# A 64-row turn of the expert activation is widened to 128 rows, and the slot choice to 128 output rows, on one core

**Profiler page.** How to read it: one execution, slowest core, us unless ns; L and a number is a source line. 1 busy time by engine, 2 the same in 40 slices (tenths; PEclk the granted TensorE clock), 3 DMA queues, 4 the chain that set the end, 5 groups by cost and what they waited for, 6 DMA issues and landing times.

```text
span 1504.4 us, 20955 instructions
## 1 busy us (share of the span) xinstructions
PE 1451.0 (96%) x6750; PEld 1126.0 (75%) x6750; DVE 1322.6 (88%) x1741; ACT 1010.7 (67%) x1358; POOL 12.1 (1%) x23
## 2 busy tenths in 40 slices
PE   8999999999799999999999999989999999999998
PEld 8998786577677777777777777667777777777775
DVE  4798989964899999999999977689999999999995
ACT  5443444153687878886887866488887787887783
POOL 0000100000000000000000000000000000000000
PEclk9999999999999999999999999989999999999999
DMA  8974543444499999999999993279999999999994
GB/s 219 361 243 147 168 141 104 139 149 171 174 342 410 409 384 386 406 407 368 403 409 371 407 403 150 71 256 391 408 402 362 404 409 387 390 401 375 406 409 196
DMA packets 159756, 471.55 MB, mean 313 GB/s; under 512 B 20922, under 2 KB 40844, under 8 KB 159284
## 3 DMA queue, kind: packets, MB, share of 16 engines
q1 hardware_dynamic: 158148, 466.85, 81.9%
q10 hardware_dynamic: 1520, 3.59, 0.7%
HBM read 468.30 MB, written 4.21 MB: 314 GB/s over the span
## 4 chain that ended last, share of the span: by engine, by line
PE 59%; DVE 25%; issue 7%; ACT 4%; SPq 2%; DMA 2%; DVEq 1%; ACTq 0%; POOL 0%
DVE ring_lo L1225 16%; PE ps L1988 9%; PE ps L1989 8%; PE ps L1990 8%; PE ps L2367 7%; PE ps L2368 7%; PE ps L2401 5%; PE ps L2070 3%; PE ps L2378 2%; ACT split_hi L757 2%; DVE cat L1225 1%; PE ps L2296 1%; DVE x_sb L1748 1%; PE ps L2335 1%; PE ps L1969 1%
## 5 line engine op out<-in xcount | busy, mean ns | idle before, releaser
L1225 DVE TENSOR_TENSOR ring_lo<-ring,split_hi 128x1024 fp32r<-128x1024 f32 x796 | 924.4, 1208 | 69.0 <-ACT split_hi L757 68.6
L757 ACT ACTIVATE split_hi<-ring 128x1024 fp32r<-128x1024 f32 x796 | 779.9, 1051 | 36.0 <-DMA ring<-in_w_in_e 15.2
L2367 PE MATMUL ps<-split_hi,cat 128*128 128x512 f32 x1024 | 411.7, 402 | 10.6 <-DVE ring_lo L1225 9.8
L2368 PE MATMUL ps<-ring_lo,cat 128*128 128x512 f32 x1024 | 402.9, 393 | 0.0
L1988 PE MATMUL ps<-split_hi,cat 128*128 128x512 f32 (+1 forms) x592 | 250.0, 422 | 10.0 <-DVE cat L1225 8.3
L2367 PEld LDWEIGHTS ps<-split_hi,cat 128*128 128x128 f32 x1024 | 193.7, 189 | 74.0 <-DVE ring_lo L1225 27.3
L1989 PE MATMUL ps<-ring_lo,cat 128*128 128x512 f32 (+1 forms) x592 | 230.2, 389 | 0.0
L1990 PE MATMUL ps<-split_hi,cat 128*128 128x512 f32 (+1 forms) x592 | 230.1, 389 | 0.0
L2368 PEld LDWEIGHTS ps<-ring_lo,cat 128*128 128x128 f32 x1024 | 194.1, 190 | 38.2
L757 ACT ACTIVATE cat<-ps 128x512 fp32r<-128x512 f32 (+2 forms) x118 | 72.3, 619 | 148.3 <-PE ps L2378 114.3
L1988 PEld LDWEIGHTS ps<-split_hi,cat 128*128 128x128 f32 x592 | 111.8, 189 | 60.9 <-DVE ring_lo L1225 18.5
(11 more groups left out here) (237 smaller groups left out, 1144.7 us busy)
## 6 DMA issues: line engine op xcount, KB each, us to landing
ring<-in_w_gate SPq DMA_DIRECT2D x128, 1024.0 KB, 7.2
ring<-in_w_up SPq DMA_DIRECT2D x128, 1024.0 KB, 10.2
ring<-in_w_down SPq DMA_DIRECT2D x128, 1024.0 KB, 8.8
ring<-in_w_in_e SPq DMA_DIRECT2D x16, 1024.0 KB, 6.4
ring<-in_w_out_e SPq DMA_DIRECT2D x16, 1024.0 KB, 5.0
ring<-in_w_in_e SPq DMA_DIRECT2D x30, 512.0 KB, 5.0
ring<-in_pool_w_o SPq DMA_DIRECT2D x4, 1024.0 KB, 10.9
ring<-in_w_in_e SPq DMA_DIRECT2D x12, 256.0 KB, 6.2
```

What stands on the lines that cost most here:

```text
L757: return nc.scalar.activation(out, in_, ACT.Copy, scale=scale)
L1225: return tt(dst, full, hi.bitcast(F32), ALU.subtract)
L2367: mm(ps[:, bank, :], tokens, hi[:, k, :], start=q == 0 and k == 0, stop=False)
L2368: last = mm(ps[:, bank, :], tokens, lo[:, k, :], start=False, stop=q == 7 and k == 1)
```

**Old kernel.**

| what | before |
|---|---|
| median of 3 runs (lowest to highest) | 1507.44 us (1505.35 to 1508.17) |
| span of the profiled execution | 1504.4 us |
| TensorE busy (PE), share of the span | 1451.0 us, 96% |
| weight loads on TensorE (PEld) | 1126.0 us, 75% |
| VectorE busy (DVE) | 1322.6 us, 88% |
| ScalarE busy (ACT) | 1010.7 us, 67% |
| chain that ended last | PE 59%, DVE 25%, issue 7%, ACT 4% |
| products of line 2378 (`turn_act`) | 256 records, 68.2 us |
| products of lines 2335 and 2337 (`choose_slots`) | 128 + 128 records, 20.3 + 11.0 us |
| granted TensorE clock, every stretch read from 420 us on | 1.00 |

**Reference program.**

```python
def hier_moe(x, norm_w, wg, bg, we, be, w_gate, w_up, w_down):
    h = rms_norm(x, norm_w).reshape(-1, D)
    ...   # top-1 of 4 groups, top-2 of 4 experts inside it -> combine (T, 16)
    y = jnp.zeros((T, D), jnp.float32)
    for e in range(N_EXPERTS):                       # 16 experts, 2048 -> 512 -> 2048
        a = jax.nn.silu(h @ w_gate[e]) * (h @ w_up[e])
        y = y + combine[:, e:e + 1] * (a @ w_down[e]).astype(jnp.float32)
    return x + y.reshape(B, S, D).astype(x.dtype)
```

**Change tried.**

`choose_slots` loads 128 columns instead of 64 (its own 64 slots and the 64 that follow) and writes 128 output rows, of which the lower 64 are not read. `turn_act` contracts over all 128 rows of `act` and `place`. GpSimd zeroes their lower 64 rows, and the 64 columns behind the last expert's slots, once a layer; `choose_slots` waits for that.

```diff
+        def own_slots(t, e):
+            at = slots_at + t * EPG * SLOTS + e * SLOTS
+            return work[:, at:at + P]
...
         pick_slot, o2 = cut(o2, NT, EPG * SLOTS)
+        beyond_slots, o2 = cut(o2, SLOTS)
+        slots_at = GAIN_AT + D + EPG * SLOTS
...
+            def pad_rows(l):
+                pool.wait_ge(logits_done, l + 1)
+                nc.gpsimd.memset(beyond_slots, 0.0).then_inc(padded, 1)
+                pool.wait_ge(padded, 3 * l + 1)
+                nc.gpsimd.memset(act[SLOTS:P, :], 0.0).then_inc(padded, 1)
+                nc.gpsimd.memset(place[SLOTS:P], 0.0).then_inc(padded, 1)
+
             root(1)
+            pad_rows(0)
             root(2)
             root(3)
+            pad_rows(1)
...
                 def choose_slots(p):
                     pe.wait_ge(m["pick_ready"], p + 2)
+                    pe.wait_ge(padded, 3 * l + 3)
                     for e in range(EPG):
-                        own = lambda t: pick_slot[:, t, e * SLOTS:(e + 1) * SLOTS]
                         for t in range(NT):
-                            mm(ps[0:SLOTS, BANK_T, e * P:(e + 1) * P], own(t), pick[:, t, :], start=t == 0, stop=t == NT - 1)
+                            mm(ps[:, BANK_T, e * P:(e + 1) * P], own_slots(t, e), pick[:, t, :], start=t == 0, stop=t == NT - 1)
                         for t in range(NT):
-                            last = mm(ps[0:SLOTS, BANK_M, 8 * e:8 * e + EPG + 1], own(t), comb_now[:, t, :],
+                            last = mm(ps[:, BANK_M, 8 * e:8 * e + EPG + 1], own_slots(t, e), comb_now[:, t, :],
                                       start=t == 0, stop=t == NT - 1)
...
                         for k in range(FC):
-                            last = mm(ps[:, BANK_T, k * P:(k + 1) * P], act.rearrange("p (j k) -> p k j", k=FC)[0:SLOTS, k, :],
-                                      place[0:SLOTS, e, :], start=True, stop=True)
+                            last = mm(ps[:, BANK_T, k * P:(k + 1) * P], act.rearrange("p (j k) -> p k j", k=FC)[:, k, :],
+                                      place[:, e, :], start=True, stop=True)
```

More of the change, by code:

```diff
@@ L446, in build @@
         route_step = sem("route_step")
+        padded = sem("padded")
         moe = []
```

**Predicted.** TensorE, 96% busy with 59% of the chain, was taken as nearly the whole bound; -12.8 us at turns plus 5.6 us at choices gave -7.2 us, about 5 reaching the end: 1502.4 us, range 1494 to 1509 us.

**Outcome.** The kernel needs nearly the same time, 0.27% more.

| what | before | changed |
|---|---|---|
| median of 11 runs each, one beside the other (lowest to highest) | 1506.82 us (1501.69 to 1508.94) | 1510.00 us (1508.75 to 1512.17) |
| ratio to before, 95% interval | | 1.0027 (1.0016 to 1.0039) |
| span of the profiled execution | 1504.4 us | 1507.8 us |
| TensorE busy | 1451.0 us | 1438.4 us |

The widened kernel is slower by 0.27%, about 4 us by this ratio (the medians differ by 3.2 us), although TensorE's busy time fell by 12.6 us. The page of the changed kernel says where to look.

The account below looks back on a forecast made before the run.

Parts of the forecast that it names:

- The seams of the turn: At each of 32 turns, seams between 64-row and 128 by 128 products, about 0.4 us, go, giving back 12.8 us.
- The pace inside the turn: In the turn, loading the strided operand sets the pace, eight loads in 1.94 us; zeroed rows change nothing.
- The cost of the choice: Each of eight slot choices loads 128 columns, not 64: 1.1 us more, less 0.4 us of seams; about 5.6 us.
- The zeroing: GpSimd's zeroing, done twice, is early and off the path.
- The sum: For TensorE, -12.8 + 5.6 = -7.2 us, of which about 5 us reach the end: 1502.4 us.
- The way to the other side: Turn's seams come from its strided load and stay, choices grow 1.1 us each: 1516 us; slower by over 0.2%: 0.17.

**Why the prediction was wrong.**

The main cause of the outcome is the slot choice. It loads 128 columns where it loaded 64, takes 4.04 us instead of 3.43 us, and lies behind TensorE's wait for VectorE and ahead of a wait of ScalarE for its result, where most of what TensorE spends shows. With the choice alone widened the kernel is 0.29% slower (interval 0.17 to 0.42%), as the whole change is (0.27%, interval 0.16 to 0.39%).

- **The seams of the turn.** The prediction put the change from 128 by 128 products to a 64-row turn and back at 0.4 us a turn and said that widening gives it back. TensorE's time at a turn fell by 0.49 us. This step was right. The Trainium skill, TensorEngine Tiling (Array Packing), section Key Properties, says that a change of tiling mode drains TensorE. The traces fit this: the 64-row turn's first load waited 0.35 us, the 128-row turn's starts 0.23 us ahead of its first product and under the one before. They show the wait, not what the engine does in it.
- **The pace inside the turn.** It was forecast to stay, since the loading of the strided operand sets it: eight loads take 1.94 us with 64 rows and with 128. Right.
- **The cost of the choice.** Forecast 0.7 us a choice (1.1 us of loads less 0.4 us of seams), 5.6 us in all; measured 0.61 us and 4.9 us. Right in kind and nearly in size, but put together otherwise. The forecast priced a five-column product at 0.12 us with 128 columns loaded, which no row gives (the 32 products that it pointed at take 0.14 us each); it measured 0.09 us, so these products add 0.65 us a choice. The 128-column products, put at no cost, add 0.25 us (four of them take 0.53 us instead of 0.47 us), and the seams give back about 0.3 us. The Trainium skill, TensorE: Matmul & The Clock Gate, section Step-by-step: what each phase is for, says that a weight load takes time by its columns and not by its rows. The traces agree on the rows: from 64 to 128 rows the turn's load went from 324 to 325 ns. From 64 to 128 columns the choice's went from 137 to 192 ns, which is longer but not twice as long.
- **The zeroing.** Forecast to be off the path. With the zeroing and the wide turn but the old choice the kernel took 0.9991 of the time before. Right.
- **The sum.** "-12.8 + 5.6 = -7.2 us, of which about 5 us reach the end" is the step that failed. It took TensorE's 96% busy share and its 59% of the chain as one rate at which its microseconds turn into time. The two terms lie in different places. The saving at the turn stands ahead of a wait that VectorE's order sets: VectorE makes the low part of the turned activation, which the down product needs, behind four weight splits (at 30 of the 32 turns), and reaches it as late as before. The first down product then starts 1.08 us on average behind the product ahead of it, where it was 0.67 us; 32 times 0.41 us is 13.1 us of the 15.7 us saved, and TensorE's wait for VectorE there grew from 8.3 to 21.1 us. With the turn alone widened the time stayed (ratio 0.9991, interval 0.9980 to 1.0002). The cost of the choice stands behind that wait, and ScalarE and then VectorE wait for its result: ScalarE's wait for the choices grew from 7.0 to 15.3 us, and to 14.1 us with the choice alone widened. In that kernel about 4.4 of the choice's 4.9 us reached the end (interval 2.6 to 6.3 us). With next to none of the saving and most of the cost the sum comes out near the 4 us that were measured.
- **The way to the other side.** The prediction gave 0.17 to an end slower by over 0.2%, and named as the strongest way there that the seams stay (1516 us). The seams gave back 0.49 us a turn, and it ended slower all the same, because what they gave back was waited away behind the turn. The side was allowed for, but for a reason that did not come to pass.

That it was VectorE's order is shown by moving it. With the low part one split earlier the kernel before ran in 0.9929 of its time, the changed one in 0.9903 of that same time, and the mean distance to the first down product from the one ahead of it fell to 0.28 and 0.30 us. The profile before already held the sign: TensorE waited 8.3 us for VectorE at exactly these products.

**What to carry to other kernels.**

Where one engine is 96% busy, ask of each saving which wait comes next behind it, and of each cost which engine is waiting for its end; a short wait already there (8.3 us over the span) can be the sign that another engine's order sets the moment. Here a saving of 15.7 us ahead of it changed the time by nothing clear of the noise until that order was moved. An average over the chain can't stand in for this, since here that saving and a cost of 4.9 us on the same engine came out as a loss of 4 us. A form that makes two neighbours alike may be worth it, but first price what the wider form loads.

**What the runs showed of the hardware.**

The turn's operand is read with four columns' distance. Its load takes 1.7 times as long as one of the same 64 by 128 form read side by side (324 against 186 ns), and 64 or 128 rows make no difference to it. Weight loads by form, in the changed kernel (busy us, mean ns; line 2108 reads side by side):

```profile
L2396 PEld LDWEIGHTS ps<-work 128*128 128x128 f32 x256 | 62.1, 325 | 1.5
...
L2353 PEld LDWEIGHTS ps<-work 128*128 128x128 f32 x128 | 17.5, 192 | 0.7
...
L2108 PEld LDWEIGHTS ps<-work 64*128 64x128 f32 x64 | 5.9, 186 | 2.2 <-issue 2.1
```

And in the kernel before:

```profile
L2378 PEld LDWEIGHTS ps<-work 64*128 64x128 f32 x256 | 62.1, 324 | 11.5 <-issue 8.5 <-DVE work L1771 2.9
...
L2335 PEld LDWEIGHTS ps<-work 128*64 128x64 f32 x128 | 13.3, 137 | 2.9 <-issue 2.9
```

The waits ahead of the turn's loads, 11.5 us for 256 loads before, are 1.5 us once the turn has the form of its neighbours.
